# A decoder layer with 16 experts: tokens brought to their experts through DRAM rows and transposes in place of one-hot products

## The chip, the core and the metric

The kernel runs on one core of a Trainium2 chip. The metric is the device time of one execution in microseconds. Each engine (TensorE, VectorE, ScalarE, GpSimd, and SyncE, which here only issues DMAs) works through its own list in order, and they meet through semaphores. In the profile they are PE (with PEld for its weight loads), DVE, ACT, POOL and SP.

## What is computed

One layer: a mixer (norm, one wide input projection, three branches, a merge, an output projection), then a mixture of experts, and a last norm. The change lies in the second part, of which this is the reference, with 512 tokens of width 1024, 16 experts of width 512 in 4 groups, and two experts for each token:

```python
h = rmsnorm(x, norm2_g)
grp_prob = softmax(t @ w_grp + b_grp); g_p, g_idx = top_k(grp_prob, 1)
...
e_val, e_idx = top_k(sel, TOP_K)          # 2 experts of the group
e_w = softmax(e_val) * g_p
...
for e in range(N_EXPERTS):
    hid = silu(t @ w1[e]) * (t @ w3[e])
    out = out + gate[:, e:e + 1] * (hid @ w2[e])
return rmsnorm(x + out, final_g)
```

All data is fp32.

## The kernel before

**Products.** Every fp32 product is three TensorE passes over operands that were split in two (`three`, L1257 to L1259: hi by hi, hi by lo, lo by hi). A weight is split by ScalarE, which writes `w_hi` (L464), and then by VectorE, which writes `w_lo` as raw minus hi (L789). The unit is a sub: 256 rows of a weight by 512 columns. Four slots hold split subs (`SUB_SLOTS`), so ScalarE may begin a sub only when TensorE has used the one four before it (`sub_used`), VectorE follows ScalarE (`hi_made`), and TensorE follows VectorE (`lo_made`).

**Weights.** SyncE loads them in chunks of 1 MB, two subs each, to six raw slots (`RAW_SLOTS`, L274). A load waits for `lo_made` of the sub that ends the slot's last chunk. A chunk of `moe_w1` or `moe_w3` is 512 rows by 512 columns with row (c k p) on partition p, so each partition gets 4 pieces of 2 KB; `moe_w2` is cut by columns, also in pieces of 2 KB.

**Mixer.** 27 jobs in a list (`JOBS`), up to 475 us of the span, on TensorE almost without a gap. At its end the last projection adds to x and, tile by tile of 128 tokens, `root_of`, L1026 and `turn_h2` make the normed tokens `h2_nat` (2 buffers), their transposes for the router, and their hi and lo halves `rows_hi` and `rows_lo`, which stay in SBUF.

**Routing.** VectorE picks the experts, ranks the tokens within an expert with a small product (L1397), and makes `slot_tab` (which slot of expert e token p of tile t has, else -1) and `pos_i` (rows of DRAM for the two results of a token, L1131). Each expert has a block of 128 slots; more tokens than 128 in one expert would need extra blocks (`n_extra`, up to 7). In this data there are none.

**Gather.** Blocks come in pairs (2i, 2i+1). VectorE compares `slot_iota` with `slot_tab` (L1080) and gets `one_hot`, tokens by 256 slots. TensorE then multiplies `rows_hi` and `rows_lo` with it (`gather`, L1413 and L1414), four column chunks to a half h, over four token tiles: 32 matmuls of 256 columns to a half. The result in PSUM is the pair's tokens transposed; ScalarE writes its hi (L684) and VectorE its lo (L1108) to one half of `h_hi` and `h_lo`.

**Expert loop.** `body(e)` for e = 1 to 15, on TensorE: transpose the hidden values of e-1 (`turn_hid`, L1422), w1 of e (4 subs), `gather(e + 2)` (not in the last two), w3 of e (4 subs), w2 of e-1 (4 subs). ScalarE: `hid_hi` of e-1, splits of w3, silu of e, splits of w2, splits of the next w1 (with the two `sel_hi` between them in odd bodies), the left half of y (L701). VectorE the same way, with `hid_of` (silu times w3's result), `hid_lo`, and the right half of y (L1125). GpSimd waits for both halves, does a one-element operation (`tick`) that carries the waits, and stores y to `expert_rows` in DRAM (L430); y has one buffer, so the next y waits for `y_stored`. After the last body, GpSimd reads the two rows of each token back with 8 indirect DMAs (L439), VectorE adds them with their weights, and the last norm follows.

Of the kernel before, what the change touches and what calls it, by code (L numbers as in the profile page):

```python
# [25 lines left out]
P = 128  # L26
SEQ, D = 512, 1024
# [4 lines left out]
N = 512  # L32
# [55 lines left out]
def trunk(nc, x, norm1_g, w_in, conv_a_w, w_a_out, conv_b_w, conv_b_b, lru_wa, lru_ba, lru_wx,  # L88
# [10 lines left out]
    w1_c = moe_w1.rearrange("l e (c k p) n -> (l e) c p k n", p=P, k=4)  # L99
    w3_c = moe_w3.rearrange("l e (c k p) n -> (l e) c p k n", p=P, k=4)  # L100
    w2_c = moe_w2.rearrange("l e (k p) (c n) -> (l e) c p k n", p=P, n=N)

    y_dram = nc.dram_tensor("expert_rows", (SLOTS, D), F32, kind="Internal").ap()
    y_blocks = y_dram.rearrange("(b p) d -> b p d", p=P)

    with ExitStack() as ctx:
# [42 lines left out]
        xtra_at = sb("xtra_at", [P, EXTRAS + 2, TT])  # L149
# [9 lines left out]
        h2_nat = [flat["td"][:, 0:D], flat["td"][:, D:2 * D]]  # L159
        h2_t = [flat["tc"][:, i * D:(i + 1) * D].rearrange("p (k s) -> p k s", s=P) for i in range(2)]  # L160
        hid = flat["ta"][:, D:D + DE]
        silu = flat["ta"][:, D + DE:D + 2 * DE]
# [7 lines left out]
        slot_tab = sg[:, 0, 0:(NE + EXTRAS + 2) * TT].rearrange("p (b t) -> p b t", t=TT)  # L170
# [97 lines left out]
        def _(sp):  # L268
# [49 lines left out]
            def expert_chunk(c0, turn, src):  # L318

                load(c0, turn, raw[:, c0 % RAW_SLOTS, :, :], src,  # L320
                     12 * turn + chunk_end(c0 - RAW_SLOTS))

            for i, w in enumerate((w1_c, w1_c, w3_c, w3_c)):
                expert_chunk(MIX_CHUNKS + i, 0, w[0, i % 2])


            def body(e, last=False):
                c0 = MIX_CHUNKS + 4
                turn = e - 1
                if not last:  # L330
                    for i, w in enumerate((w1_c, w1_c, w3_c, w3_c)):
                        expert_chunk(c0 + i, turn, w[e, i % 2])
                for i in range(2):
                    expert_chunk(c0 + (i if last else 4 + i), turn, w2_c[e - 1, i])
# [14 lines left out]
            with sp.If(n_extra > 0):  # L349
                with sp.Fori(0, EXTRAS) as j:  # L350
                    with sp.If(n_extra > j):
                        e = sp.value_load(xtra_i[0:1, bass.ds(j, 1)], min_val=0, max_val=NE - 1)
                        c0 = XTRA_BASE[0]
                        for i, w in enumerate((w1_c, w1_c, w3_c, w3_c, w2_c, w2_c)):
                            expert_chunk(c0 + i, j, w[e, i % 2])
# [8 lines left out]
        def _(pool):  # L364
# [7 lines left out]
            pool.dma_start(w_r[:, :, 0:NG], router_grp_w[0].rearrange("(k p) g -> p k g", p=P)).then_inc(s("router_in"), 16)  # L372
            pool.dma_start(w_r[:, :, NG:20], router_exp_w[0].rearrange("(k p) g -> p k g", p=P)).then_inc(s("router_in"), 16)
# [4 lines left out]
            nc.gpsimd.iota(xtra_at[:, :, :], pattern=[[-P, EXTRAS + 2], [0, TT]], base=-NE * P, channel_multiplier=0,  # L378
                           allow_small_or_imprecise_dtypes=True).then_inc(s("iotas"), 1)

# [24 lines left out]
            for at in range(NE * P, SLOTS, SEQ):  # L405
                n_rows = min(SEQ, SLOTS - at)
                pool.dma_start(y_dram[at:at + n_rows, :], flat_x[0:n_rows, :]).then_inc(s(f"filled{at}"), 16)
            for at in range(NE * P, SLOTS, SEQ):
                pool.wait_ge(s(f"filled{at}"), 16)

# [8 lines left out]
            def carry_waits(n):  # L419

                if not (isinstance(n, int) and n == 0):
                    pool.wait_ge(s("ticks"), n)
                nc.gpsimd.tensor_tensor(tick[:, :], ones16[:, 0:1], ones16[:, 0:1], MUL).then_inc(s("ticks"), 1)

            def store(b, n):

                pool.wait_ge(s("y_left"), n + 1)
                pool.wait_ge(s("y_right"), n + 1)
                carry_waits(n)
# [1103 lines left out]
```

## Time and profile before

| | us |
|---|---|
| median of 3 runs | 862.43 (860.32 to 863.32) |
| span of the profiled execution | 858.5 |
| TensorE busy | 806.4 (94%) |
| VectorE busy | 586.9 (68%) |
| ScalarE busy | 443.3 (52%) |
| GpSimd busy | 32.2 (4%) |
| bytes moved by DMA | 168.14 MB, mean 196 GB/s |

The page gives for the profiled execution its span only, from the first to the last instruction, which is 3.9 us under the median of the runs. Busy time is the sum over one engine's instructions. It says how full an engine is, not whether it is late; for that one reads the waits and the chain that ended last. The stages: mixer to 475, norm and routing to 492, first gathers and expert 0 to 519, bodies 1 to 15 to 823, results of the last expert, read back, sum and last norm to 858.5.

### The profile page before, as it was taken

What the parts mean: (1) busy time and instruction counts of PE and PEld (TensorE: products, weight loads), DVE (VectorE), ACT (ScalarE), POOL (GpSimd) and SP (SyncE); (2) the same over time, 40 slices, a digit from 0 to 9 for tenths busy, and PEclk for the clock granted to TensorE, in tenths of its full rate; (3) what the DMA queues carried; (4) which work ended last, traced back from release to release, by engine and by line L of the source; (5) the groups of instructions that cost most, each with busy time, mean ns of one, the idle gap of its engine ahead of it and who ended that gap; (6) DMA issues with size and microseconds to landing.
All of it is one profiled execution on the core that took longest, in us unless ns stands there. A gap on an engine that the chain in (4) does not pass through costs nothing.

```text
span 858.5 us, 10590 instructions
## 1 busy us (share of the span) xinstructions
PE 806.4 (94%) x3851; PEld 677.1 (79%) x3851; DVE 586.9 (68%) x710; ACT 443.3 (52%) x534; POOL 32.2 (4%) x69
## 2 busy tenths in 40 slices
PE   3999999999999999999999699999999999999960
PEld 3888888888888888888888597888888888888750
DVE  5526484237389554992555687888888888888956
ACT  5221344214374426653334446777767676767842
POOL 4000000000000000000000000000000000000022
PEclk8999999999999999999999789999999999999995
DMA  9612725132421422323371038999999999999936
GB/s 322 223 62 98 258 64 175 43 117 80 148 98 28 145 98 98 98 60 138 98 245 50 1 122 273 326 335 332 326 331 333 330 327 336 315 348 315 375 113 252
DMA packets 80356, 168.14 MB, mean 196 GB/s; under 512 B 3064, under 2 KB 5744, under 8 KB 80256
## 3 DMA queue, kind: packets, MB, share of 16 engines
q1 hardware_dynamic: 75744, 148.65, 50.5%
q0 software_dynamic: 4480, 18.99, 6.1%
q8 instruction: 23, 0.38, 0.2%
q14 instruction: 13, 0.11, 0.0%
q10 hardware_dynamic: 96, 0.03, 0.0%
HBM read 157.16 MB, written 14.16 MB: 200 GB/s over the span
## 4 chain that ended last, share of the span: by engine, by line
PE 91%; DVE 4%; DMA 3%; issue 1%; ACT 1%; SPq 0%; POOL 0%; POOLq 0%; DVEq 0%
PE ps L1257 27%; PE ps L1258 27%; PE ps L1259 27%; PE ps L1413 4%; PE ps L1414 4%; DMA raw<-in_w_in_dram 1%; DVE w_lo L789 1%; DMA raw<-expert_rows,pos_i 1%; PE ps L1302 1%; PE ps L1422 1%; DVE m L1236 0%; DVE m L1205 0%; DMA expert_rows<-tc 0%; PE ps L1292 0%; DVE h_lo L838 0%
## 5 line engine op out<-in xcount | busy, mean ns | idle before, releaser
L789 DVE TENSOR_TENSOR w_lo<-raw,w_hi 128x1024 fp32r<-128x1024 f32 (+1 forms) x275 | 328.3, 1219 | 205.0 <-ACT w_hi L464 198.3
L464 ACT ACTIVATE w_hi<-raw 128x1024 fp32r<-128x1024 f32 (+1 forms) x275 | 288.2, 1058 | 279.0 <-PE ps L1259 275.7
L1257 PE MATMUL ps<-w_hi,h_hi 128*128 128x512 f32 x448 | 177.2, 396 | 2.4 <-DVE h_lo L1119 1.4
L1257 PE MATMUL ps<-h_hi,w_hi 128*128 128x512 f32 x448 | 175.5, 392 | 3.1 <-DVE h_lo L838 3.1
L1258 PE MATMUL ps<-h_lo,w_hi 128*128 128x512 f32 x448 | 175.2, 391 | 0.0
L1259 PE MATMUL ps<-h_hi,w_lo 128*128 128x512 f32 x448 | 175.1, 391 | 0.0
L1258 PE MATMUL ps<-w_lo,h_hi 128*128 128x512 f32 x448 | 174.8, 390 | 0.0
L1259 PE MATMUL ps<-w_hi,h_lo 128*128 128x512 f32 x448 | 174.8, 390 | 0.0
L1257 PEld LDWEIGHTS ps<-h_hi,w_hi 128*128 128x128 f32 x448 | 84.6, 189 | 21.2 <-DVE h_lo L838 3.3
L1257 PEld LDWEIGHTS ps<-w_hi,h_hi 128*128 128x128 f32 x448 | 84.2, 188 | 21.3 <-issue 1.9
L1259 PEld LDWEIGHTS ps<-h_hi,w_lo 128*128 128x128 f32 x448 | 84.5, 189 | 17.6
L1258 PEld LDWEIGHTS ps<-h_lo,w_hi 128*128 128x128 f32 x448 | 84.6, 189 | 17.5
L1259 PEld LDWEIGHTS ps<-w_hi,h_lo 128*128 128x128 f32 x448 | 84.1, 188 | 18.0
L1258 PEld LDWEIGHTS ps<-w_lo,h_hi 128*128 128x128 f32 x448 | 84.3, 188 | 16.1
L1413 PE MATMUL ps<-h_hi,y_hi 128*128 128x256 f32 x256 | 64.4, 290 | 2.1 <-DVE h_hi L1080 2.1
L1414 PE MATMUL ps<-h_hi,y_lo 128*128 128x256 f32 x256 | 64.3, 290 | 0.0
L1257 PE MATMUL ps<-y_hi,w_hi 128*128 128x512 f32 x148 | 57.7, 390 | 0.0
L1258 PE MATMUL ps<-y_lo,w_hi 128*128 128x512 f32 x148 | 57.6, 390 | 0.0
L1259 PE MATMUL ps<-y_hi,w_lo 128*128 128x512 f32 x148 | 57.6, 389 | 0.0
L1413 PEld LDWEIGHTS ps<-h_hi,y_hi 128*128 128x128 f32 x256 | 50.9, 199 | 2.8 <-DVE h_hi L1080 2.2
L1414 PEld LDWEIGHTS ps<-h_hi,y_lo 128*128 128x128 f32 x256 | 51.0, 199 | 0.5
L1257 PEld LDWEIGHTS ps<-y_hi,w_hi 128*128 128x128 f32 x148 | 27.8, 188 | 6.1 <-issue 0.4
(218 smaller groups left out, 590.0 us busy)
## 6 DMA issues: line engine op xcount, KB each, us to landing
raw<-in_moe_w_dram SPq DMA_DIRECT2D x96, 1024.0 KB, 5.8
raw<-in_w_in_dram SPq DMA_DIRECT2D x28, 1024.0 KB, 5.3
expert_rows<-tc POOLq DMA_DIRECT2D x15, 512.0 KB, 6.2
raw<-in_w_b_out_dram SPq DMA_DIRECT2D x4, 1024.0 KB, 5.1
raw<-in_w_o_dram SPq DMA_DIRECT2D x4, 1024.0 KB, 5.3
m<-in_x_dram SPq DMA_DIRECT2D x4, 512.0 KB, 5.2
raw<-in_w_a_out_dram SPq DMA_DIRECT2D x2, 1024.0 KB, 6.7
raw<-in_w_c_out_dram SPq DMA_DIRECT2D x2, 1024.0 KB, 5.1
```

What stands on the lines that cost most here:

```text
L464: nc.scalar.activation(w_hi[:, dst_slot, 0:cols_n, :], src, ACT.Copy).then_inc(hi_made, 1)
L789: V.tensor_tensor(w_lo[:, slot, 0:n, :], src, w_hi[:, slot, 0:n, :], SUB).then_inc(lo_made, 1)
L1257: T.matmul(o, a_hi, b_hi, start=start, stop=False)
L1258: T.matmul(o, a_hi, b_lo, start=False, stop=False)
L1259: return T.matmul(o, a_lo, b_hi, start=False, stop=stop)
L1302: ins = T.matmul(ps[:, bank(JOB["w_o1"], t), 0:20], h2_t[t % 2][:, k, :], w_r[:, k, :], start=(k == 0), stop=(k == KD - 1))
L1413: T.matmul(o, rows_hi[:, t, c], one_hot[:, t, :], start=(t == 0), stop=False)
L1414: ins = T.matmul(o, rows_lo[:, t, c], one_hot[:, t, :], start=False, stop=(t == TT - 1))
L1422: ins = T.transpose(ps[:, 1, k * P:(k + 1) * P], hid[:, k * P:(k + 1) * P], ident[:, :])
```

## The change

- **Scatter.** Once `pos_i` is known (`pos_known`), GpSimd writes every token's normed row to two rows of a new DRAM tensor `spread_rows`, with 8 indirect DMAs of 128 rows of 4 KB (2 results by 4 tiles). `h2_nat` has four buffers now, and L1026's successor writes each row's columns in another order (column k + 8q goes to place 128k + q), reading both inputs at steps of 8 values. `hid` and `silu` move to another tile for that.
- **Blocks.** After all 8 have landed, GpSimd loads blocks 2 and 3 (512 KB each), and later block e + 4 before it stores y of e. TensorE transposes a block with 8 fp32 transposes (`turn_block`); ScalarE and VectorE split it (`block_hi`, `block_lo`), one block in each body. Blocks 0 and 1 still come from the one-hot product.
- **Weights.** `moe_w1` and `moe_w3` are laid with row (p k) on partition p, 8 KB in one run for each partition of a chunk, which is why the columns of the tokens are reordered, and the router's weights too. `moe_w2` is cut by rows, in runs of 4 KB; `down` therefore uses each sub for both halves of y.
- **y.** ScalarE takes both halves in one operation (`y_of`), VectorE none. The `tick` falls except on the path of extra blocks.
- **Fill.** All rows of `spread_rows` are written once from x in the mixer stage, by 6 DMAs behind the 2 that fill `expert_rows`.

```diff
+    w1_rows = moe_w1.rearrange("l e (p k) n -> (l e) p k n", k=KD)
+    w2_rows = moe_w2.rearrange("l e (k p) d -> (l e) p k d", p=P)
...
-        h2_nat = [flat["td"][:, 0:D], flat["td"][:, D:2 * D]]
+        h2_nat = [flat["td"][:, 0:D], flat["td"][:, D:2 * D], flat["ta"][:, D:2 * D], flat["ta"][:, 0:D]]
+        block_rows = [flat["td"][:, 0:D], flat["td"][:, D:2 * D]]
...
+            def up_chunk(c0, turn, w, e, half):
+                load(c0, turn, raw[:, c0 % RAW_SLOTS, :, :], w[e, :, 4 * half:4 * half + 4, :],
                      12 * turn + chunk_end(c0 - RAW_SLOTS))
+            def down_chunk(c0, turn, e, half):
+                load(c0, turn, raw[:, c0 % RAW_SLOTS, :, :].rearrange("p (k a) n -> p k (a n)", a=2),
+                     w2_rows[e, :, 2 * half:2 * half + 2, :], 12 * turn + chunk_end(c0 - RAW_SLOTS))
...
+            for at in range(0, SLOTS, SEQ):
+                n_rows = min(SEQ, SLOTS - at)
+                pool.dma_start(spread_dram[at:at + n_rows, :], flat_x[0:n_rows, :]).then_inc(s("spread_filled"), 16)
...
+            pool.wait_ge(s("pos_known"), 1)
+            for k in range(2):
+                for t in range(TT):
+                    nc.gpsimd.indirect_dma_start(out=spread_dram[:, :],
+                                                 out_offset=bass.IndirectOffsetOnAxis(ap=pos_i[:, k, t:t + 1], axis=0),
+                                                 in_=h2_nat[t], in_offset=None).then_inc(s("spread"), 16)
+            pool.wait_ge(s("spread"), 16 * 2 * TT)
...
-            store(0, 0)
-            with pool.Fori(1, NE - 1) as e:
+            load_block(2)
+            load_block(3)
+            for e in range(NE - 1):
+                if e + 4 < NE:
+                    pool.wait_ge(s("sel_got"), e + 3)
+                    load_block(e + 4)
                 store(e, e)
...
+            def block_hi(n, h):
+                act.wait_ge(s("sel_got"), n + 1)
+                nc.scalar.activation(block_of(h_hi, h), block_bank(h), ACT.Copy).then_inc(s("sel_hi"), 1)
...
-                nc.scalar.activation(y_out[:, 0:N], ps[:, 2, :], ACT.Copy).then_inc(s("y_left"), 1)
+                nc.scalar.activation(y_out, ps[:, 2:4, :].rearrange("p a b -> p (a b)"), ACT.Copy).then_inc(s("y_made"), 1)
...
                 silu_of(e, i1, turn)
+                if more_to_come:
+                    block_hi(e + 1, 0 if odd else 1)
...
-                V.scalar_tensor_tensor(out=h2_nat[t % 2], in0=m_rows[:, t, :], scalar=stat[:, 3, t:t + 1], in1=norm2_row,
-                                       op0=MUL, op1=MUL).then_inc(s("h2"), 1)
+                V.scalar_tensor_tensor(out=h2_nat[t].rearrange("p (k q) -> p k q", k=KD),
+                                       in0=m_rows[:, t, :].rearrange("p (q k) -> p k q", k=KD), scalar=stat[:, 3, t:t + 1],
+                                       in1=norm2_row.rearrange("p (q k) -> p k q", k=KD), op0=MUL, op1=MUL).then_inc(s("h2"), 1)
...
+            def turn_block(b, h, loads):
+                pe.wait_ge(s("sel_lo"), b - 1)
+                pe.wait_ge(s(f"block_in{h}"), 16 * loads)
+                for k in range(KD):
+                    ins = T.transpose(block_bank(h)[:, k, :], block_rows[h][:, k * P:(k + 1) * P], ident[:, :])
+                ins.then_inc(s("sel_got"), 1)
...
             gather(0)
             gather(1)
             w1_of(0, False, i0, 0, first=True)
-            gather(2, 0, 2)
             w3_of(0, False, i0, 0, first=True)
...
                 w1_of(e, odd, i1, e - 1)
                 if more_to_come:
-                    gather(e + 2, int(odd), None if odd else pair + 2)
+                    turn_block(e + 1, 0 if odd else 1, loads)
                 w3_of(e, odd, i1, e - 1)
```

Two places in the order of instructions, before and after.

TensorE in the loop over bodies, from the last sub of w1 to the first of w3. Before (an odd body; the first row stands for a sub's six matmuls, the two gather rows alternate 16 times):

```order
L1257 MATMUL ps<-w_hi,h_hi 128x512 [waits lo_made]
...
L1413 MATMUL ps<-h_hi,y_hi 128x256 [waits sel_lo]
L1414 MATMUL ps<-h_hi,y_lo 128x256
...
L1431 REGISTER_ALU [waits hid_lo]
L1257 MATMUL ps<-w_hi,h_hi 128x512 [waits lo_made]
```

After (the even body behind the loop, same place; here the wait for hid_lo is on the matmul):

```order
L1259 MATMUL ps<-w_hi,h_hi 128x512 [waits lo_made]
...
L1421 MATMUL ps<-ident,td 128x128 [waits block_in1,sel_lo]
L1421 MATMUL ps<-ident,td 128x128 x7
L1259 MATMUL ps<-w_hi,h_hi 128x512 [waits lo_made,hid_lo]
```

32 matmuls of 256 columns gave way to 8 transposes, which wait for a block from DRAM.

GpSimd between the reload of x at the mixer's end and the stores of y. Before:

```order
L417 DMA m<-in_x_dram 128x4x1024 [waits m_split]
L423 TENSOR_TENSOR tick<-ones 128x1 [waits y_right,y_left]
L430 DMA expert_rows<-tc 128x1024
...
L423 TENSOR_TENSOR tick<-ones 128x1 [waits ticks,y_right,y_left]
L430 ISA
L430 DMA expert_rows<-tc 128x1024
```

After:

```order
L434 DMA m<-in_x_dram 128x4x1024 [waits m_split]
L439 DMA spread_rows<-td,pos_i 2944x1024 [waits pos_known]
L439 DMA spread_rows<-td,pos_i 2944x1024
L439 DMA spread_rows<-ta,pos_i 2944x1024 x2
...
L447 DMA td<-spread_rows 128x1024 [waits h2_lo,h2_turned,spread]
L447 DMA td<-spread_rows 128x1024
L447 DMA td<-spread_rows 128x1024 [waits sel_got]
L452 DMA expert_rows<-tc 128x1024 [waits y_made]
```

Eight scatters and the block loads stand ahead of the stores of y, on one queue.

## Rows read from the trace of the kernel before

**Rows 1.** The page: part 1 (busy us, share, instructions), and the chain by line.

```profile
PE 806.4 (94%) x3851; PEld 677.1 (79%) x3851; DVE 586.9 (68%) x710; ACT 443.3 (52%) x534; POOL 32.2 (4%) x69
...
PE ps L1257 27%; PE ps L1258 27%; PE ps L1259 27%; PE ps L1413 4%; PE ps L1414 4%; DMA raw<-in_w_in_dram 1%; DVE w_lo L789 1%; DMA raw<-expert_rows,pos_i 1%; PE ps L1302 1%; PE ps L1422 1%; DVE m L1236 0%; DVE m L1205 0%; DMA expert_rows<-tc 0%; PE ps L1292 0%; DVE h_lo L838 0%
```

**Rows 2.** Windows by body: length, busy us (count) per engine, clock, DMA share, GB/s.

```profile
602.47:623.13 20.66, 20.66 (x111) 17.76 (x109) 17.40 (x17) 15.25 (x17) 0.76 (x2) 1.00 0.92 331
747.40:768.19 20.79, 20.79 (x111) 17.69 (x109) 17.82 (x18) 14.29 (x16) 0.76 (x2) 1.00 0.95 329
788.68:806.58 17.90, 17.44 (x79) 13.91 (x78) 17.73 (x18) 14.45 (x16) 0.77 (x2) 1.00 1.02 351
806.58:823.38 16.80, 16.80 (x78) 13.91 (x77) 15.87 (x15) 13.97 (x15) 0.76 (x2) 1.00 0.63 236
```

**Rows 3.** Chain of 440 to 545: start us, us, what.

```profile
460.25 0.87 PE ps L1292 x8
...
477.25 1.30 DVE td L1026
...
525.26 0.23 PE ps L1259
529.32 0.23 PE ps L1257
...
540.23 0.44 PE ps L1422 x4
```

**Rows 4.** Groups of instructions, 520 to 830: busy us, mean ns, idle before.

```profile
L789 DVE TENSOR_TENSOR w_lo<-raw,w_hi 128x1024 fp32r<-128x1024 f32 x183 | 217.9, 1221 | 29.9 <-ACT w_hi L464 23.7
L464 ACT ACTIVATE w_hi<-raw 128x1024 fp32r<-128x1024 f32 x180 | 189.5, 1061 | 84.5 <-PE ps L1259 84.1
...
L684 ACT ACTIVATE h_hi<-ps 128x1024 fp32r<-128x1024 f32 x14 | 14.1, 1010 | 0.0
...
L1125 DVE COPY tc<-ps 128x512 f32<-128x512 f32 x15 | 10.3, 684 | 0.0
...
L701 ACT ACTIVATE tc<-ps 128x512 f32<-128x512 f32 x15 | 8.8, 585 | 0.0
```

**Rows 5.** Waits of SP, 550 to 800: us in total, times, longest.

```profile
SPq L274 <- DVE w_lo L789: 202.9, 73, 6.1
```

**Rows 6.** DMA queues, 550 to 800: packets, MB, share of 16 engines' time.

```profile
q1 hardware_dynamic: 38207, 75.86, 87.3%
q0 software_dynamic: 1869, 6.81, 6.7%
```

**Rows 7.** Windows of a few us, columns as in rows 2.

```profile
12.00:16.00 4.00, 1.77 (x11) 1.20 (x9) 2.25 (x5) 2.12 (x3) 0.00 (x0) 1.00 1.02 383
612.00:614.00 2.00, 2.00 (x11) 1.67 (x11) 1.23 (x1) 0.36 (x1) 0.00 (x0) 1.00 1.04 404
496.00:498.00 2.00, 2.00 (x12) 2.00 (x11) 1.67 (x12) 0.00 (x0) 0.00 (x0) 0.50 1.05 391
```

**Rows 8.** Timeline of VectorE, 455 to 545: start us, us, what.

```profile
458.54 1.29 DVE L1026 SCALAR_TENSOR_TENSOR td<-m,stat,tb 128x1024 f32<-128x1024 f32 x1
...
486.21 0.20 DVE L1053 TENSOR_SCALAR sg<-sg 128x64 f32<-128x64 f32 x1
...
499.64 0.17 DVE L1131 CAST pos_i<-pos_two 128x8 int32<-128x8 f32 x1
...
506.54 0.20 DVE L1140 TENSOR_SCALAR sg<-sg 128x36 f32<-128x36 f32 x1
```

**Rows 9.** Lines L439 and L430: ns min/median/max, first and last start; us to landing.

```profile
L439 POOL DMA_INDIRECT raw<-expert_rows,pos_i x8: 937/945/1629, 830.7 to 842.9; - x8
...
DMA to landing us min/median/max: 4.8/5.8/8.4
...
DMA to landing us min/median/max: 2.9/6.2/8.1
```

More of the change, by code:

```diff
@@ L1170, in _, with body @@
                 moe_lo(i1, 0, c1, k)
-            def body(e, odd, more_to_come=True, first=False, last=False):
+            def body(e, odd, more_to_come=True, last=False):
                 turn = e - 1
@@ L1176, in body @@
                     moe_lo(i1, turn, c1, k)
-                if more_to_come and odd:
-                    slots(e + 3, e + 3)
+                if more_to_come:
+                    block_lo(e + 1, 0 if odd else 1)
                 for k in range(8, 12):
@@ L1183, in body @@
                 for k in range(4):
-                    if more_to_come and odd and k % 2 == 0:
-                        sel_lo(e + 1 + k // 2, k // 2)
                     if last and k == 2:
                         hid_lo(e)
-                        y_half(e - 1, i1 + 12, turn)
                     moe_lo(i1, e, c1, k)
-                if not last:
-                    y_half(e - 1, i1 + 12, turn, first)
-            body(1, True, first=True)
+            body(1, True)
             with dve.Fori(2, NE - 2, 2) as e:
@@ L1225, in _ @@
                         hid_lo(b)
-                        y_half(NE - 1 + j, ix + 12, j)
             with dve.If(n_extra > 0):
@@ L1399, in _, with gather @@
             ins.then_inc(s("ranked"), 1)
-            def gather(n, h, pairs=None, first=False):
-                if pairs is not None:
-                    pe.wait_ge(s("slots"), pairs)
-                if isinstance(n, int) and n == 0:
+            def gather(h):
+                if h == 0:
+                    pe.wait_ge(s("slots"), 1)
                     pe.wait_ge(s("h2_lo"), TT)
-                if not first:
-                    pe.wait_ge(s("sel_lo"), n - 1)
                 for k in range(4):
@@ L1443, in down, with w1_of @@
                     slot = (i0 + k0 + i) % SUB_SLOTS
-                    for k in range(2):
-                        kk = 2 * (i % 2) + k
-                        ins = three(ps[:, banks + i // 2, :], hid_t_hi[:, kk, :], hid_t_lo[:, kk, :],
-                                    w_hi[:, slot, k, :], w_lo[:, slot, k, :], kk == 0, kk == 3)
+                    for half in range(2):
+                        ins = three(ps[:, banks + half, :], hid_t_hi[:, i, :], hid_t_lo[:, i, :],
+                                    w_hi[:, slot, half, :], w_lo[:, slot, half, :], i == 0, i == 3)
                     ins.then_inc(sub_used, 1)
-            def w1_of(b, odd, halves, i0, turn, first=False):
+            def w1_of(b, odd, i0, turn, first=False):
                 if not first:
                     pe.wait_ge(s("silu"), b)
-                up(i0, turn, 0, ps[:, 0, :], odd, halves)
+                up(i0, turn, 0, ps[:, 0, :], odd, b + 1, by_halves=first)
             def w3_of(b, odd, i0, turn, first=False):
```

159 lines of the change are left out of this document (69 added, 90 removed).

## The prediction

> **What bounds the kernel now.** I read four views in this order. The page's part 1 and its chain of work that ended last [rows 1] show TensorE busy for 94% of the span, and three fp32 product lines and the two gather lines (L1413, L1414, 4% each) hold 89% of the chain: what ends last is TensorE's own queue. The windows, one for each expert body, say it of the expert stage [rows 2]: in 602.47:623.13 TensorE is busy 20.66 of 20.66 us at granted clock 1.00, VectorE 17.4, ScalarE 15.25, and the DMA side moves 331 GB/s. Bodies 2 to 13 run from 540.23 [rows 3] to 788.68 [rows 2], 12 x 20.70 us. The groups of 520 to 830 [rows 4] give the followers' idle time: ScalarE's L464 stood 84.5 us, 84.1 of it behind TensorE, so the weights had always landed. Last, SP's own wait [rows 5]: it stood 202.9 of 250 us behind w_lo, that is, for a free raw slot. So the queue is limited by slots, not by bandwidth. That is the cover which the change uses up.
>
> **TensorE in a body.** A gather of half a pair of blocks is 32 matmuls; in the chain it lies between 525.49 and 529.32, 3.83 us [rows 3]. One stood in every body from 1 to 13 and three ahead of them; 16 in all. After the change gathers 0 and 1 stay (they make blocks 0 and 1), and 14 fall. Each is replaced by 8 fp32 transposes of 128x128, and the same kind took 0.87 us for 8 (L1292) and 0.44 for 4 (L1422) [rows 3]; I take 0.90. A body that TensorE bounds is then 20.70 - 3.83 + 0.90 = 17.77 us. All of this lies on the path.
>
> **Do the splitters follow at 17.77 us?** VectorE's mean over an odd and an even body is (17.40 + 17.82)/2 = 17.6 busy [rows 2]; it loses the half copy of y (L1125, 0.68) and, in every second body, a slot compare of L789's size (1.22) [rows 4], and keeps one 128x1024 h_lo in each body, where before two stood in every second one. That leaves 17.6 - 0.7 - 0.6 = 16.3, 92% of 17.77. ScalarE takes y as one 128x1024 operation, which L684 prices at 1.01, for 0.585 at L701 [rows 4]: 14.8 + 0.4 = 15.2. Step by step: while w3 runs, block_hi starts when TensorE has turned the block, 0.95 after w1's end, behind silu, and ends 2.9 after it; block_lo ends at 4.2, and the three w2 splits behind it at 5.4, 6.5 and 7.7, hid at 8.4, the fourth split at 9.6. TensorE asks for the four at 6.4, 7.7, 9.1 and 10.5. The smallest lead is 0.9 us, and the next body's splits catch up. So nobody but TensorE or the DMA side can be last, with little room. Body 14 of before (788.68:806.58), the one that has no gather behind two h_lo, shows the risk: VectorE busy 17.73 of 17.90, TensorE 17.44 [rows 2].
>
> **The DMA side in a body.** Weights are 6 x 1.049 = 6.29 MB, the stored y 0.52, and new is a block of spread rows, 0.52: 7.34 MB. In 17.77 us that is 413 GB/s, above anything sustained here. What the engines can do: 550 to 800 us put 75.86 MB of 2 KB runs through in 87.3% of 16 engines' time, and 6.81 MB of 4 KB runs in 6.7% [rows 6], that is 348 and 407 GB/s if the queue were full. The first is too low, since runs at the end of a queue wait: with nine chunks queued, 12:16 moved 383 GB/s, and 612:614 404 [rows 7]. Now w1 and w3 come in runs of 8 KB (128x2048 for a chunk) and w2, y and blocks in runs of 4 KB. Bounds: 383 GB/s, no gain from long runs, 19.16 us a body; TensorE's 17.77 if over 413. I take 405, nearest to the 4 KB row and to 404: 7.34/0.405 = 18.1 us, DMA last by 0.3. For bodies 2 to 13 that is 12 x (18.1 - 20.70) = **-31.2**. Body 14 was 17.90 and has one turn now: 18.1, **+0.2**. Body 15 turns no block and keeps its 16.80 [rows 2]: 0.
>
> The Trainium skill (DMA: Bandwidth & Descriptors, Where 436 GB/s comes from) says that about 358 GB/s of HBM binds a core's loads. The trace disagrees where it queued most: 383 and 404 [rows 7]. By 358 a body would take 20.5 us and nearly all of the gain would go; rival C is this case.
>
> **Ahead of the bodies.** Gather 2 between w1 and w3 of expert 0 falls with nothing in its place: **-3.8**. Body 1 loses 3.83 - 0.90 = 2.9, and waits for block 2. pos_i is made at 499.8 [rows 8], the four norm operations below shift it to 501.4. GpSimd then issues 8 scatters; the row of 8 indirect reads has 0.945 each, and 12.2 us from first to last with a wait inside [rows 9], so 0.95 to 1.74 each; I take 1.3: issued by 511.8. They carry 4.2 MB beside about 2 MB of weights, 16 us at 383 to 404, so the last lands near 518.5. All 8 must land before the first load is issued (0.57, landing 6.2 in the median [rows 9]), and that load shares the engines with weights: near 526.5. TensorE asks for block 2 at 525.49 - 3.83 + 1.6 = 523.3. Stall 3 us, ends 0 (landing at the medians with no sharing) and 9 (1.74 each, landings 8.4 and 8.1). Behind this wait stand on TensorE all of w3 of expert 1, and on ScalarE block_hi and the splits for w2. Body 1: -2.9 + 3 = **+0.1**. Block 3 is issued right behind and has a whole body.
>
> **The norm in strides.** L1026 wrote 1024 contiguous values in 1.30 us [rows 3]; now both inputs are read 32 bytes apart. The nearest row for far reads is L1140: 36 values 64 bytes apart in 0.20, as long as L1053 takes for 64 contiguous ones, with 0.17 for 8 (L1131) [rows 8]. Over those 0.17 a far value costs about twice a near one, so up to +1.1 each; none if strides are free. I take 1.0. Four of them; the last is on the chain (+1.0), the first ends at 459.83 and TensorE wants it at 460.25 (+0.6), the two between are hidden in waits for w_o. Together **+1.6**, ends 0 and 1.9. The Trainium skill (SBUF — State Buffer, Door 1: The DMA port swizzle) has SBUF lines of 16 bytes and a penalty for each access in a new line. The trace agrees in L1140; at no penalty the sum would be 1.6 lower.
>
> **Edits at nothing.** Six fills of spread rows (12 MB) in the mixer stage: GpSimd waits there for the gates until 436 anyway, and weights run six slots ahead; if the cover fails it is one chunk, some 5 us. Router weights in other runs: loaded 450 us early. The three ticks and eight small table operations of VectorE: in time that it waits. POOL's stores now stand behind a wait for sel_got, which is signalled half a body before y_made. **Tail**: y of expert 14 ahead of the last split costs ScalarE 0.43: **+0.4**.
>
> **Sum**: 1.6 - 3.8 + 0.1 - 31.2 + 0.2 + 0.4 = -32.7 us. It is made against the profiled span of 858.5, which gives 825.8; the median of the runs is 862.43, 3.9 above it, and I carry the difference over: **829.7 us**.
>
> **Rivals.** A, long runs bring nothing: a body takes 19.16 us at 383 GB/s. -18.5 for twelve, +1.3 for body 14, the rest -1.7: 843.5 us. For it: 383 is the only long full stretch; against it the 407 of 4 KB runs. B, TensorE still bounds: 17.77, -35.2 and -0.1, 825.4 us. For it: slots give slack of several us; against: it needs 413 GB/s. C, the other side: the DMA engines cannot carry a seventh and eighth half MB at all, because the 331 GB/s of the bodies is already their mean limit with stores mixed in (their busy share reads 0.92 [rows 2]). A body takes 7.34/0.331 = 22.2 us: +18.0, +4.3, -1.7: 883.0 us. It decides from 356 GB/s down, where 13 bodies cost what they did. Against: the SP wait and 404. D, scatter late: writes of 4 KB rows at half the rate of the reads put block 2 at 535; a stall of 12 us, 9 over my term. The granted clock was still 0.50 (1.2 GHz) at 496:498 [rows 7], some us after the idle routing stretch, and after such a stall could be again; for that I add 3: 841.7 us. E, the change does not do what it says, if the runs of 8 KB were cut again: then it is A.
>
> **Chances.** Forecast (bodies 17.9 to 18.6) 0.45; B 0.21; A 0.18; D 0.10; C 0.06. C ends slower; between C and the others lies 0.01 for no change. A measurement here tells 0.3% (2.6 us) from nothing. Faster 0.93, same 0.01, slower 0.06. The range takes in B with a stall of 0 and free strides (825.4 - 3 - 1.6 = 820.8), A and D, and what A gains or loses with its stall: 821 to 846; outside it are C and some of A with D.
>
> **What would show it.** Per body: 18.1 us with the DMA share at 1 and ScalarE's splits waiting for raw (forecast), 17.8 with no such wait (B), 19.2 with 383 GB/s (A), above 20.6 (C). TensorE's only wait for a block is that for block 2, near 3 us. L1026's successor near 2.3 us. Wrong would make it: VectorE or ScalarE named as what ended TensorE's waits in the bodies, a wait for blocks in each body, or stores that land later than one body.

## The result, and the profile after

| | before | after |
|---|---|---|
| median of 4 runs each, us | 862.59 (860.32 to 863.32) | 833.07 (830.35 to 835.74) |
| ratio, with 95% interval | | 0.9666 (0.9643 to 0.9690) |
| span of the profiled execution | 858.5 | 831.9 |
| TensorE busy | 806.4 (94%) | 765.8 (92%) |
| bytes moved | 168.14 MB | 191.71 MB |

The kernel became 29.5 us faster by the medians, 26.6 by the spans; forecast was 829.7. The total hides two terms that missed in opposite directions: the bodies gave 5 us more than forecast, and the wait for block 2 took 10 more.

The page of after, part 1 and the chain by line, against [rows 1]. L1259 to L1261 are the three passes, L1421 the transposes of a block, L439 the scatter:

```profile
PE 765.8 (92%) x3515; PEld 636.9 (77%) x3515; DVE 574.2 (69%) x679; ACT 450.0 (54%) x534; POOL 50.2 (6%) x81
...
PE ps L1259 26%; PE ps L1261 26%; PE ps L1260 26%; PE ps L1421 2%; DMA spread_rows<-ta,pos_i 2%; DMA raw<-in_w_in_dram 1%; POOL spread_rows L439 1%; DMA td<-spread_rows 1%; PE ps L1429 1%; DMA expert_rows<-td 1%; DMA raw<-expert_rows,pos_i 1%; DVE m L1238 0%; DVE m L970 0%; DVE h_lo L869 0%; DVE h_lo L979 0%
```

The two gather lines, 8% of the chain of before, are no longer among the lines shown, and three new ones stand in the chain that are no work of TensorE: the scatter's landing, its issue on GpSimd, the landing of a block. Together 4%, and all of it is one place.

Windows by body, columns as in [rows 2]: bodies 3, 13, 14 and 15.

```profile
567.33:585.02 17.69, 17.69 (x86) 14.74 (x85) 16.66 (x16) 15.21 (x16) 1.06 (x2) 1.00 1.01 399
...
744.26:761.95 17.69, 17.69 (x87) 14.74 (x85) 16.66 (x16) 15.21 (x16) 0.54 (x1) 1.00 1.00 402
761.95:779.65 17.70, 17.70 (x87) 14.75 (x85) 16.61 (x16) 15.20 (x16) 0.54 (x1) 1.00 0.98 384
779.65:796.44 16.79, 16.79 (x78) 13.90 (x77) 15.44 (x14) 14.28 (x15) 0.53 (x1) 1.00 0.56 203
```

From 20.7 to 17.69 us, TensorE busy without a gap, every body alike. The DMA side stands beside it at full share. The queues of 550 to 770 us (packets, MB, share of 16 engines' time; the line ahead of them sums them), against [rows 6]:

```profile
DMA packets 17310, 90.76 MB, mean 413 GB/s; under 512 B 1552, under 2 KB 1552, under 8 KB 10915
...
q1 hardware_dynamic: 13871, 78.14, 87.3%
q0 software_dynamic: 3434, 12.56, 14.1%
```

7.34 MB a body in 17.69 us is 415 GB/s. Who was late, TensorE or the transfers, is told by the waits of 520 to 800 (us in total, times, longest) and by SP's of 560 to 790, against [rows 5]:

```profile
ACT w_hi L496 <- PE ps L1261: 40.0, 136, 1.6
DVE h_lo L1135 <- ACT h_hi L729: 15.5, 14, 13.3
...
PE ps L1421 <- DMA td<-spread_rows: 12.9, 1, 12.9
POOL td L447 <- DMA spread_rows<-ta,pos_i: 12.3, 1, 12.3
```

```profile
SPq L284 <- DVE w_lo L820: 175.9, 76, 3.2
```

ScalarE stood 40.0 us before its splits, all behind TensorE and none behind raw weights, where before it was 84.1 over a stretch that is 30 us longer [rows 4]. SP still waits for slots. TensorE has one wait of size, 12.9 us, once.

That wait, in the chain of after from 502 to 550 (start us, us, what):

```profile
508.07 4.07 POOL spread_rows L439
...
514.95 12.94 DMA spread_rows<-ta,pos_i
...
528.18 7.86 DMA td<-spread_rows
536.18 1.94 PE ps L1421 x8
538.12 0.43 PE ps L1259
...
549.63 0.44 PE ps L1429 x4
```

Seven scatters took 0.95 to 1.04 us of GpSimd, the fifth 4.07. The last landed 12.94 us after its issue, the block 7.86 after its own. And the eight transposes behind it took 1.94 us instead of 0.87. The windows (columns as in [rows 2]) say why; the first of them lies in the long issue:

```profile
510.00:512.00 2.00, 2.00 (x11) 1.65 (x10) 2.00 (x3) 1.83 (x2) 2.00 (x1) 1.00 0.48 68
```

```profile
524.00:526.00 2.00, 0.00 (x0) 0.00 (x0) 1.96 (x2) 0.89 (x2) 0.00 (x0) 0.90 1.03 432
526.00:528.00 2.00, 0.00 (x0) 0.00 (x0) 0.00 (x0) 0.00 (x0) 0.00 (x0) 0.50 1.01 428
```

```profile
538.00:540.00 2.00, 2.00 (x8) 1.57 (x8) 0.79 (x1) 1.02 (x1) 0.53 (x1) 0.69 0.20 33
```

TensorE had been idle since 523.25, its granted clock fell from 0.90 in the one window to 0.50 (1.2 GHz) in the next, and it was at full speed again only some 3 us after work came back. In 510:512 the transfers moved 68 GB/s. That need not be a sign of the long issue: before, which has no scatter, moved 0 to 8 GB/s from 502 to 512, a stretch in which no weights were loaded.

Last the norm, line L1054 of after (ns min/median/max, first and last start), against L1026's 1.30 us [rows 3]:

```profile
L1054 DVE SCALAR_TENSOR_TENSOR td<-m,stat,tb x2: 2157/2234/2310, 458.5 to 463.1; 128x1024 f32<-128x1024 f32 x2
L1054 DVE SCALAR_TENSOR_TENSOR ta<-m,stat,tb x2: 2070/2218/2366, 469.9 to 478.0; 128x1024 f32<-128x1024 f32 x2
```

The difference of the spans, put together from the starts of the stages:

| stretch | before | after | change | predicted |
|---|---|---|---|---|
| up to body 1 | 518.6 | 516.3 | -2.3 | -2.2 |
| body 1, with the wait for block 2 | 21.6 | 33.3 | +11.7 | +0.1 |
| bodies 2 to 13 | 248.4 | 212.3 | -36.1 | -31.2 |
| bodies 14 and 15 | 34.7 | 34.5 | -0.2 | +0.2 |
| behind body 15 | 35.1 | 35.5 | +0.4 | +0.4 |
| span | 858.5 | 831.9 | -26.6 (the rows sum to -26.5) | -32.7 |

### The profile page after: what moved, and what is told of

The parts are those of the page before. It is cut to its first block, busy times and chain, and to the rows that moved or that the text cites. A ratio compares the mean times of both kernels' runs of the same rounds, so it can differ in the third digit from the quotient of the medians.

```text
span 831.9 us, 9771 instructions
## 1 busy us (share of the span) xinstructions
PE 765.8 (92%) x3515; PEld 636.9 (77%) x3515; DVE 574.2 (69%) x679; ACT 450.0 (54%) x534; POOL 50.2 (6%) x81
## 2 busy tenths in 40 slices
DMA packets 51042, 191.71 MB, mean 230 GB/s; under 512 B 3512, under 2 KB 6192, under 8 KB 42560
## 4 chain that ended last, share of the span: by engine, by line
PE 81%; issue 9%; DMA 5%; DVE 2%; POOL 1%; ACT 1%; SPq 0%; DVEq 0%; POOLq 0%; ACTq 0%
PE ps L1259 26%; PE ps L1261 26%; PE ps L1260 26%; PE ps L1421 2%; DMA spread_rows<-ta,pos_i 2%; DMA raw<-in_w_in_dram 1%; POOL spread_rows L439 1%; DMA td<-spread_rows 1%; PE ps L1429 1%; DMA expert_rows<-td 1%; DMA raw<-expert_rows,pos_i 1%; DVE m L1238 0%; DVE m L970 0%; DVE h_lo L869 0%; DVE h_lo L979 0%
## 5 line engine op out<-in xcount | busy, mean ns | idle before, releaser
L1259 PE MATMUL ps<-w_hi,h_hi 128*128 128x512 f32 x448 | 177.5, 396 | 2.0 <-DVE h_lo L1146 1.4
L1259 PE MATMUL ps<-h_hi,w_hi 128*128 128x512 f32 x448 | 175.3, 391 | 3.1 <-DVE h_lo L869 3.1
L1261 PE MATMUL ps<-h_hi,w_lo 128*128 128x512 f32 x448 | 175.0, 391 | 0.0
L1261 PE MATMUL ps<-w_hi,h_lo 128*128 128x512 f32 x448 | 174.9, 391 | 0.0
L1259 PEld LDWEIGHTS ps<-h_hi,w_hi 128*128 128x128 f32 x448 | 84.6, 189 | 21.1 <-DVE h_lo L869 3.3
L1259 PEld LDWEIGHTS ps<-w_hi,h_hi 128*128 128x128 f32 x448 | 84.5, 189 | 19.0 <-DVE h_lo L1146 1.7
L1261 PEld LDWEIGHTS ps<-h_hi,w_lo 128*128 128x128 f32 x448 | 84.5, 189 | 17.8
L1261 PEld LDWEIGHTS ps<-w_hi,h_lo 128*128 128x128 f32 x448 | 84.2, 188 | 17.8
L1259 PE MATMUL ps<-y_hi,w_hi 128*128 128x512 f32 x148 | 57.7, 390 | 0.0
L1261 PE MATMUL ps<-y_hi,w_lo 128*128 128x512 f32 x148 | 57.6, 389 | 0.0
L1259 PEld LDWEIGHTS ps<-y_hi,w_hi 128*128 128x128 f32 x148 | 27.8, 188 | 6.1 <-issue 0.4
L1261 PEld LDWEIGHTS ps<-y_hi,w_lo 128*128 128x128 f32 x148 | 27.8, 188 | 5.8
L1260 PEld LDWEIGHTS ps<-y_lo,w_hi 128*128 128x128 f32 x148 | 27.8, 188 | 5.7
L1135 DVE TENSOR_TENSOR h_lo<-ps,h_hi 128x1024 fp32r<-128x1024 f32 x14 | 17.2, 1226 | 15.5 <-ACT h_hi L729 15.5
L1421 PE MATMUL ps<-ident,td 128*128 128x128 f32 x112 | 15.4, 283 | 12.9 <-DMA td<-spread_rows 12.9
```

What stands on the lines that cost most here:

```text
L1135: V.tensor_tensor(block_of(h_lo, h), block_bank(h), block_of(h_hi, h), SUB).then_inc(s("sel_lo"), 1)
L1259: T.matmul(o, a_hi, b_hi, start=start, stop=False)
L1260: T.matmul(o, a_hi, b_lo, start=False, stop=False)
L1261: return T.matmul(o, a_lo, b_hi, start=False, stop=stop)
L1421: ins = T.transpose(block_bank(h)[:, k, :], block_rows[h][:, k * P:(k + 1) * P], ident[:, :])
```

## The experiments

My theory after this reading: the bodies are bound by TensorE with the DMA side a hair below its limit, the long runs matter only by that hair, and the stall of 13 us is the price of a scatter that is issued late and lands behind queued weights. Rivals: long runs are worth the whole step to 413 GB/s; the DMA side has room left; the stall is set by the scatter's issue alone. "Before" in a ratio is the kernel before on the same chip.

**The long runs alone.** The kernel before with the new layout of the weights, and with it the strided norm; products with one-hot stay.

```diff
-    w1_c = moe_w1.rearrange("l e (c k p) n -> (l e) c p k n", p=P, k=4)
+    w1_rows = moe_w1.rearrange("l e (p k) n -> (l e) p k n", k=KD)
...
+                V.scalar_tensor_tensor(out=h2_nat[t % 2].rearrange("p (k q) -> p k q", k=KD),
```

> The kernel before, with one part of the change alone: expert weights in runs of 8 and 4 KB (and the strided norm and the router's row order that this needs). My theory: bodies are TensorE's before and after, so long runs alone leave a body at 20.7 us and the strided norm costs 2 to 3 us ahead: span near 861, ratio to before 1.003. Rival (the weights' arrival holds the bodies of before a little): a body below 20.5 us and the span under 856.

Measured: 862.66 us, ratio 1.0012 (1.0001 to 1.0024), span 861.0. A body of it, columns as in [rows 2]:

```profile
542.48:563.30 20.82, 20.82 (x110) 17.67 (x109) 17.87 (x18) 14.35 (x16) 0.77 (x2) 1.00 0.91 330
```

Where TensorE holds a body at 20.7 us, long runs give nothing. The span is 2.5 us longer; 2.3 of it stand ahead of body 2 (542.48 instead of 540.23), where the norm is. The medians differ by 1.3.

**Short runs in the kernel after.** The other direction: after with pieces of 2 KB, and so with the plain norm.

```diff
-    w1_rows = moe_w1.rearrange("l e (p k) n -> (l e) p k n", k=KD)
+    w1_rows = moe_w1.rearrange("l e (c k p) n -> (l e) c p k n", p=P, k=4)
...
+                V.scalar_tensor_tensor(out=h2_nat[t], in0=m_rows[:, t, :], scalar=stat[:, 3, t:t + 1], in1=norm2_row,
```

> The changed kernel with this part undone: weights in runs of 2 KB, norm and router in plain order. My theory: 7.34 MB a body now need 415 GB/s in 17.69 us, and 2 KB runs gave 383 to 388 where many were queued, so the DMA side ends last: a body near 19.0 us, ScalarE waiting for raw, 13 x 1.3 = 17 us more, 2.8 less for the norm, span near 846. Rival (the chunk slots alone set the rate, run length does not matter): 17.7 us a body, span near 829.

Measured: 832.53 us, ratio 0.9668 (0.9650 to 0.9686), span 828.4: no slower than after, so the theory fell in size. Its chain from 600 to 830 shows what happens (start us, us, what):

```profile
666.70 1.07 ACT w_hi L495
...
668.93 1.23 DVE w_lo L819
670.32 15.01 DMA raw<-in_moe_w_dram
685.42 1.07 ACT w_hi L495
...
704.14 1.07 ACT w_hi L495
```

Bodies 2 to 8, up to 666, take 17.7 us, TensorE's own pace, though the transfers already move 392 GB/s at full share (560:600). My reading is that six raw slots full of weights are a lead that is being used up: from 560 to 660 ScalarE waited 1.4 us for raw weights, from 668 to 760 15.4. From then on the chain runs through the transfers, and a body takes up to 18.72 (the same step from 666.70 to 685.42 to 704.14): 7.34 MB in 18.72 us are 392 GB/s, and that is the rate in the windows too:

```profile
668.60:687.30 18.70, 18.07 (x85) 14.38 (x84) 16.31 (x16) 14.61 (x17) 1.06 (x2) 1.00 1.05 392
```

The five slow bodies (9 to 13) cost 4 to 5 us against after, and what follows them gives about 1 back. Body 2 began 7.1 us earlier (542.52 instead of 549.63), with the plain norm (pos_i used at 499.76 instead of 502.92) and a stall of 7.8 instead of 12.9 us, and that is more than was lost. So transfers of which six parts in seven are pieces of 2 KB top out at 392 GB/s here, and how much a rate below TensorE's demand costs depends on the lead: nothing for seven bodies, about 1 us in each of the next five. It also means that the long runs, with the strided norm that they need, gave nothing in sum: 832.53 us without them, 833.07 with them. Why the stall was shorter wasn't taken apart; the last scatter was issued 3.3 us earlier (511.65 instead of 514.95) and had landed 6.6 us earlier (the block's load followed at 521.57 instead of 528.18).

**Blocks 2 and 3 by the product.** After, with a second pair by one-hot product; the first block from DRAM is 4.

```diff
-            load_block(2)
-            load_block(3)
+            load_block(4)
+            load_block(5)
...
+            gather(0, 1)
             w3_of(0, False, i0, 0, first=True)
```

> The changed kernel, but blocks 2 and 3 also come from the one-hot product (gather 2 between w1 and w3 of expert 0, gather 3 in body 1, no turn in bodies 1 and 2), so that the first block from DRAM is block 4, two bodies later. My theory: the 13 us wait for block 2 and the slow clock after it (1 to 2 us) go, and 3.8 + 2.9 - 0.9 us of products come: 8 to 9 us faster than the changed kernel, span near 823. Rival (the scatter stays late, or the wait moves to block 4): a wait of several us in body 3, span 828 or more.

Measured: 825.90 us, ratio 0.9592 (0.9573 to 0.9610), span 823.3, no wait for a block; body 2 begins at 542.62 instead of 549.63. Its GpSimd timeline (start us, us, what):

```profile
508.46 1.14 POOL L439 DMA_INDIRECT spread_rows<-td,pos_i  x1 [0.30 <-issue]
509.90 5.20 POOL L439 DMA_INDIRECT spread_rows<-td,pos_i  x1 [0.30 <-issue]
```

The long issue is there too (5.20 us, the sixth here), and the last scatter landed at 524.7: it costs nothing once nobody waits for it. Two gathers are cheaper than the wait they replace.

**Weights held back.** After, with SP waiting for the scatter before it loads w2 of expert 0.

```diff
+            sp.wait_ge(s("spread"), 16 * 2 * TT)
+            for i in range(2):
+                down_chunk(MIX_CHUNKS + 8 + i, 0, 0, i)
```

> The changed kernel; SyncE issues the weights of w2 of expert 0 and everything behind only when all 8 scatters have landed. My theory: the scatter and the first block stand in the engines behind queued weights, and alone would land 5 to 8 us earlier: the wait for block 2 falls from 13 to 5 to 8 us, later weights come in time, span near 826. Rival (indirect writes of rows are slow by themselves, or GpSimd's issue sets it): the wait stays at 12 to 14 us, span at 832 or above.

Measured: 825.97 us, ratio 0.9593 (0.9561 to 0.9626), span 822.6. The chain of 500 to 545:

```profile
510.06 2.64 POOL spread_rows L445
...
515.51 4.08 DMA spread_rows<-ta,pos_i
...
519.88 7.55 DMA td<-spread_rows
527.57 1.94 PE ps L1427 x8
```

The scatter was issued no earlier (last at 515.51), but landed in 4.08 us instead of 12.94: 8.9 us of the landing were due to the weight loads on the same DMA engines. TensorE's wait fell from 12.9 to 2.5 us, below the 5 to 8 expected, and body 2 began 8.5 us earlier (541.15). The transposes still took 1.94.

**Half the scatter.** After with the scatter of the lower of each token's two rows only (index 0 of `pos_i`, not the first choice, as the expectation calls it). The other rows are left out, so its time is read only for what the scatter costs.

```diff
-            for k in range(2):
+            for k in range(1):
```

> The kernel after with only the four scatters of the tokens' first choices; the second choices' rows stay out of the scratch tensor, so this computes something else for them, and its time is read only for where the block of expert 2 stands. Theory: the stall of 12.9 us before block 2 has two parts, the long issue on GpSimd (5th of the eight, 4.07 us) and the landing of the last scatter behind the queued weights (12.94 us). With four scatters the last issue ends at about 507.5 us instead of 514.95, so block 2's transposes start at about 521 to 529 us instead of 536 and the stall shrinks by 7 to 13 us: span 819 to 825. Rival: the landing alone sets it and is fixed by the depth of the queued weight loads (all landed at 527 to 528 whatever is issued when): the block is turned at 534 to 536 us, stall 11 to 13 us, span 832.

Measured: 819.69 us in one execution, span 818.1, a little under the 819 to 825 expected. GpSimd's timeline:

```profile
506.34 0.95 POOL L439 DMA_INDIRECT spread_rows<-ta,pos_i  x1 [0.30 <-issue]
510.69 1.14 POOL L447 DMA_DIRECT2D td<-spread_rows  x2 [3.40 <-DMA spread_rows<-ta,pos_i]
```

No long issue, everything landed 3.4 us after the end of the last one, no wait of TensorE; the hidden values of expert 1 are turned 13.7 us earlier. The span is 13.8 shorter, as much as the wait of 12.9 and the slow transposes (1.94 - 0.87) make together. So the stall is on the path in full, and it goes away when the scatter ends early. Whether what counts is the number of rows or the time at which the last is issued this run doesn't separate. A run further down bears on it, the one with strides on TensorE. It has all eight scatters and holds no weights back:

```profile
509.50 0.95 POOL L439 DMA_INDIRECT spread_rows<-ta,pos_i  x1 [0.30 <-issue]
514.56 1.14 POOL L447 DMA_DIRECT2D td<-spread_rows  x2 [4.10 <-DMA spread_rows<-ta,pos_i]
```

Its last scatter was issued at 509.50, and all had landed 4.1 us after that issue ended, where the DMA side came to rest (10 GB/s in 514:516). So eight scatters can land nearly as fast as four, and with the run of the held weights this points to what stands beside the last one in the engines, not to the number of rows.

**Each block loaded twice.** Is there room in the transfers of after? From the fifth on, each block is loaded a second time to a spare tile: 7.86 MB a body.

```diff
+                if b >= 4:
+                    if b > 4:
+                        pool.wait_ge(s("spare_in"), 16 * (b - 4))
+                    pool.dma_start(flat["ta"][:, 0:D], spread_blocks[b]).then_inc(s("spare_in"), 16)
```

> The kernel after, with each block from the fifth on loaded a second time into a tile that nothing else uses by then: 7.86 MB of transfers a body instead of 7.34. Theory 1 (the DMA engines stand at their limit of 413 to 425 GB/s in the bodies of the kernel after as well, TensorE's 17.69 us just fits into it): the body goes to 7.86 MB / 0.42 = 18.7 us once the lead of the slots is used up, span +5 to +11 us (837 to 843). Theory 2 (there is room in the transfers, and SP's long waits for slots say so): bodies stay at 17.7 us, the rate rises to 444 GB/s, span 831 to 833.

Measured: 841.26 us, ratio 0.9747 (0.9724 to 0.9769), span 839.4. One body before its lead was spent and one after:

```profile
621.90:639.70 17.80, 17.80 (x86) 14.80 (x85) 16.24 (x15) 15.08 (x17) 1.59 (x3) 1.00 1.02 417
```

```profile
678.00:696.70 18.70, 18.61 (x86) 14.61 (x84) 16.30 (x16) 14.42 (x17) 1.58 (x3) 1.00 1.02 417
```

Theory 1 holds: once the lead is spent a body takes 18.8 us in the chain, and 7.86 MB in that time are 418 GB/s, no more than in after. SP's long waits for slots did not mean room, since a queue of six slots is kept full by waiting: it waited 182.0 us of 560 to 790 here, at the limit, and 175.9 in after. After's 415 are within 1% of this limit.

**y by both engines.** The edit of y in the change, undone: ScalarE takes the left half, VectorE the right.

```diff
-                nc.scalar.activation(y_out, ps[:, 2:4, :].rearrange("p a b -> p (a b)"), ACT.Copy).then_inc(s("y_made"), 1)
+                nc.scalar.activation(y_out[:, 0:N], ps[:, 2, :], ACT.Copy).then_inc(s("y_made"), 1)
...
+                V.tensor_copy(y_out[:, N:D], ps[:, 3, :]).then_inc(s("y_right"), 1)
```

> The kernel after with y taken out of PSUM in two halves again, the left by ACT and the right by DVE. Theory: the bodies stay bound by TensorE, DVE rises from 0.94 to about 0.97 busy of each 17.69 us, ACT falls by half a us, and the time stays within 0.3% of the kernel after (831 to 835). Rival: DVE is by then so near full that its splits come late, +0.3 to 0.8 us a body, 836 to 844 us.

Measured: 836.62 us, ratio 0.9711 (0.9691 to 0.9732), 0.4% above after, at the edge of what the intervals tell apart (after's ends at 0.9690). The time lies outside the theory's 831 to 835 and inside the rival's 836 to 844, but the rival's mechanism is not there: bodies keep 17.7 us, so no split came late. Of the 2.5 us of span 0.9 stood ahead of body 2 already, the rest behind body 15, where the last y landed in 8.46 us instead of 6.25. I call it no proven difference, and the cause of those 1.6 us stays open.

**The norm in order, strides on TensorE.** On top of the kernel with two pairs by product.

```diff
-                                      h2_nat[t][:, k * P:(k + 1) * P], ident[:, :])
+                                      h2_nat[t].rearrange("p (q k) -> p k q", k=KD)[:, k, :], ident[:, :])
```

> Blocks 2 and 3 made by the one-hot product as in the run before, long runs kept, but the norm writes its rows in order again and it is TensorE that reads every eighth column (in the 32 transposes of h2, the 8 of a block, and the one-hot products). Theory: TensorE reads a stride of 32 bytes at no cost, the norm's operation goes from 2.2 back to 1.3 us and pos_i comes 2.8 us sooner: bodies 17.7 us, span 820 to 821, time 823. Rival: a strided read costs TensorE what it costs DVE (1.7 times): the 8 transposes of a block go from 0.87 to 1.5 us, each body +0.6 us, span 829 or more.

Measured: 838.73 us, ratio 0.9725 (0.9696 to 0.9753), span 836.6: 13 us worse than its base, 10.9 of it by the start of body 2 (553.53 instead of 542.62). The first scatter came at 500.59 instead of 503.33, 2.7 us earlier where 2.8 was expected. But the one-hot products slowed down (groups of 470 to 545, first in the base, then here):

```profile
L1429 PEld LDWEIGHTS ps<-h_hi,y_hi 128*128 128x128 f32 x64 | 13.5, 211 | 2.3 <-DVE h_hi L1113 2.2
```

```profile
L1427 PEld LDWEIGHTS ps<-h_hi,y_hi 128*128 128x128 f32 x64 | 21.6, 337 | 2.3 <-DVE h_hi L1112 2.2
```

A strided weight load takes 337 ns against 211 in the mean. The base's mean has loads at the lower clock in it; by the medians it is 337 against 192. For a product of 256 columns the load isn't hidden any more: 402 ns a matmul in the median here, 283 there, and one every 0.24 us in the chain instead of 0.12. Both theories missed part: the transposes' own loads rose as well, from 140 to 193 ns, but stay hidden behind 272 ns a transpose, and bodies stay at 17.7 us.

**The strides moved to the splits.** Twice: once on the same base, once on the kernel with held weights. The norm is in order, transposes read strides, and ACT's and DVE's splits of h2 put the columns in order for the products.

```diff
-                nc.scalar.activation(rows_hi[:, t, :], h2_nat[t], ACT.Copy).then_inc(s("h2_hi"), 1)
+                nc.scalar.activation(rows_hi[:, t, :].rearrange("p (k q) -> p k q", k=KD),
+                                     h2_nat[t].rearrange("p (q k) -> p k q", k=KD), ACT.Copy).then_inc(s("h2_hi"), 1)
```

> As the run before (blocks 2 and 3 by the one-hot product, rows normed in order, transposes reading every eighth column), but the one-hot products no longer read strides: ACT's and DVE's splits of h2 put the columns in order. Theory: of the 10.9 us that the run before lost at body 2, nearly all was the 128 weight loads with a stride (338 against 211 ns a load); with them gone the norm's gain of 2.7 us stays, less what the two splits cost on the way. pos_i at 500.6 to 501.5 us, body 2 at 540 to 541 us, bodies 17.7, span 820.5 to 822, time 823 to 824.5. Rival: the splits' strides (1.2 and 1.05 us now, 2.2 and 1.6 then) move onto the way to the first one-hot product, which needs all four, and give back what the norm won: span 823 or more.

> The kernel after with the weight loads behind the scatter held back as in the held run (SP waits for the scatter ahead of expert 0's w2), and with the rows normed in order, the splits of h2 and the 8 transposes of a block reading the strides. Theory: 822.6 us of the held run less 2.7 of the norm, plus up to 1 of the splits: span 820 to 821, time 823 to 824. Rival: the gain is lost at the splits (span 822.6 or more), or at block 2, whose rows land no sooner since the products' end sets nothing there (stall 2.5 us of the held run grows to 5).

Measured: 825.97 us, ratio 0.9583 (0.9556 to 0.9610), span 824.1; and 823.52 us, ratio 0.9547 (0.9512 to 0.9581), span 822.6. Against their bases (0.9592 and 0.9593) nothing that the intervals tell apart. In the first the rival came out: the norm is back at 1.28 us, but the splits went to 2.05, and the first scatter came at 503.1 (503.33 in its base). Its timeline of VectorE:

```profile
477.86 1.28 DVE L1064 SCALAR_TENSOR_TENSOR ta<-m,stat,tb 128x1024 f32<-128x1024 f32 x1
479.62 2.05 DVE L1047 TENSOR_TENSOR y_lo<-ta,y_hi 128x1024 fp32r<-128x1024 f32 x1 [0.48 <-ACT y_hi L689]
```

In the second the span is the rival's 822.6. Its first scatter was 3.2 us sooner than in its base (501.6 against 504.82), and body 1 as well (515.1 against 518.2). That is less of a gain than it looks, because both kernels have the same code up to there: from the start of the first norm operation to that of pos_i the first took 43.6 us and the second 42.9. The base of the second took 45.0, and the five other kernels with the strided norm and plain splits, after among them, 43.5 to 44.0 (e1, without a scatter, 43.3). So the strides in the splits are worth 0 to 1 us there, and the rest is what one profiled execution differs from another. The last landing was only 1.9 us sooner, so TensorE waited 3.5 us instead of 2.5, and what it then ran was slow for longer. Its chain:

```profile
513.67 4.07 DMA spread_rows<-ta,pos_i
...
525.60 1.94 PE ps L1429 x8
...
530.96 0.43 PE ps L1269
...
531.72 0.24 PE ps L1268
```

Nine passes at 0.43 us against three in its base: 1.0 us of wait and 1.2 of slow passes, and of 3.1 us 0.8 were left at body 2 (540.2 against 541.0 at its first transpose).

Four kernels (two pairs by product, weights held, and these two) stand at 823.5 to 826.0 us, some 7 to 10 under after, and their intervals don't tell them apart. Any of them is a better kernel than after; the held weights need the smallest edit.

## Why the prediction was right, and where it was not

- **Total.** 829.7 forecast, 833.07 measured, inside the range, with a ratio on the side that was given 0.93. By the spans it is -26.6 against -32.7. That it came so near is in part luck: the bodies gave 4.9 us more than forecast and the way through body 1 took 11.6 more, two misses that cancel in half.
- **TensorE in a body: right.** 17.77 forecast without any other limit, 17.69 measured; 8 transposes 0.87 (0.90 taken).
- **The DMA rate: mis-sized.** I took 405 GB/s and called the transfers last by 0.3 us. They carried 415 and can carry 418 (blocks loaded twice), so TensorE bounds, as in rival B: -36.1 in place of -31.2. Rival A's premise that long runs bring nothing is half wrong: 2 KB pieces reach 392, not 383, and long ones 418. Over the twelve bodies with short runs the cost is 4 to 5 us, in five of them, not twelve times 1.4. I had priced a rate as a price per body from the first; in both runs over the limit it became one only after six or seven bodies. Rival C is refuted by every body here: 413 GB/s on average over 220 us, with reads and writes mixed. Rival E is too: the weights' queue moved 78.14 MB in 13871 packets, 5.6 KB each, where before it was 2.0.
  The Trainium skill (DMA: Bandwidth & Descriptors, Where 436 GB/s comes from) has the HBM side bind at about 358 GB/s for a core. The trace disagrees here, with one core at work: 413.
- **The stall for block 2: the step that failed.** "Stall 3 us, ends 0 and 9"; it was 12.9, beyond the upper end, and the clock's 1.07 on top. By parts: pos_i 1.2 late, issues complete at 515.9 instead of 511.8 (one of eight took 4.07 us), the last landing at 527.9 instead of 518.5, the block itself 7.9, which was in the bounds. I had put about 2 MB of weights beside the scatter. Holding weights back took 8.9 us off the landing, which at 418 GB/s would be 3.7 MB, an estimate. Rival D had the mechanism, and its 12 us for the stall nearly its size, though not its cause: the writes were not at half rate, since with the weights away the last scatter landed in 4.1 us. TensorE asked for the block at 523.25, as forecast (523.3), but by two misses that cancel, see the norm below.
- **The clock after the stall: right in kind** (0.50 from 526 to 538), 3 us allowed in D; 1.1 us for the transposes, and three passes at 0.43 instead of 0.23 us, another 0.6, behind them in the chain above.
- **The strided norm: right in the operation, short in the sum.** 2.07 to 2.37 us where 2.3 was taken, but the first one-hot product came 2.8 us later where +1.6 stood (first scatter 2.7 to 3.2 us earlier in the kernels with a plain norm). In 484:488 the granted clock is 0.50 in before and after, and TensorE, one step late, is busy 3.70 us there instead of 0.88: work that was pushed into the slow stretch runs at half speed. That "up to body 1" still came out at -2.3, as forecast, is luck. Gathers 0 and 1 took 10.3 us before and 9.1 after, so 1.2 of the 2.8 came back (TensorE, first product and first matmul behind them, before and then after):

```profile
492.47 0.58 PE L1413 MATMUL ps<-h_hi,y_hi 128*128 128x256 f32 x1 [2.12 <-DVE h_hi L1080]
...
502.75 0.40 PE L1257 MATMUL ps<-w_hi,h_hi 128*128 128x512 f32 x1
```

```profile
495.29 0.58 PE L1412 MATMUL ps<-h_hi,y_hi 128*128 128x256 f32 x1 [2.11 <-DVE h_hi L1105]
...
504.38 0.40 PE L1259 MATMUL ps<-w_hi,h_hi 128*128 128x512 f32 x1
```

The granted clock rose in the same window in both, 498:500 (0.94 before, 0.93 after), so gathers that began later had less of their work at the lower clock.

The Trainium skill (SBUF — State Buffer, Door 1: The DMA port swizzle) speaks of a penalty for each new line of 16 bytes. The trace agrees: at 32 bytes apart a value cost 1.7 times as much on VectorE (2.2 over 1.29).

- **Edits at nothing: held.** Fills, router weights, table operations and POOL's order show in no wait of the bodies, and with the fills beside it (334 GB/s in 90:160) TensorE stayed busy 70.00 of 70 us.
- **The tail: right in size, not in cause.** It grew by 0.4 as forecast, and ScalarE's last split did start 0.43 later behind the last turn of hidden values. But the last expert's y left PSUM 7.6 us behind that turn in both kernels (831.0 - 823.4 and 804.1 - 796.4), so the 0.43 did not reach it. What differs is the chain behind: it ran through the store of y of expert 14 before and runs through that of expert 15 now.

## What to carry to other kernels

When a change makes TensorE's work in a stage shorter, ask two things of each transfer: what is the rate that the new pace needs, and how much lead is in the buffers; a rate some 6% short cost nothing here for seven bodies, until the lead was gone. And a new round trip through DRAM isn't priced by its own bytes but by what is queued ahead of its last packet: hold the prefetch back, or let the old way serve until the new one has landed. Both cost a few lines and gave 7 us here.

## What I had not expected of the hardware

- In eight of nine kernels with eight indirect issues on GpSimd, the fifth or the sixth takes long: 4.07 us (fifth) in after, 3.77 (sixth) with short runs, 5.20 (sixth) with two pairs by product, 2.64 (fifth) with weights held; the others take 0.95 to 1.14. With only four issues there is none, and none of the eight with strides on TensorE either, where all took 0.95 to 1.04. Its cause wasn't tried for.
- A weight load of TensorE that reads every eighth fp32 value takes 337 ns instead of 192 in the one-hot products (medians), and 193 instead of 140 in a transpose. VectorE pays 1.7 times.
- Weights in pieces of 2 KB give 392 GB/s at a full queue (y and blocks stay at 4 KB), pieces of 4 and 8 KB 418. The busy share of the DMA engines reads 1.05 in the first and 1.02 in the second, so it doesn't tell the two apart.
